# Sparse attention with its scores issued one unit sooner and its exponentials ahead of its copies, and a program's end cut in halves

### Which function is being tuned?

```python
def nsa_attention(q, k_cmp, v_cmp, k_slc, v_slc, k_win, v_win, gates):
    ...                                  # 8 query heads, 2 key/value heads, width 64
        p_c = masked_softmax(s_c, mask_c)      # compressed keys: 15 blocks
        o_c = jnp.einsum('bqkgn,bnkd->bqkgd', p_c.astype(v_cmp.dtype), v_cmp)
        ...
        p_s = masked_softmax(s_s, mask_s)      # selected blocks
        o_s = jnp.einsum('bqkgm,bqkmd->bqkgd', p_s.astype(v_sel.dtype), v_sel)
        ...
        p_w = masked_softmax(s_w, mask_w)      # window of 512
        o_w = jnp.einsum('bqkgw,bwkd->bqkgd', p_w.astype(v_w.dtype), v_w)
        return gc[..., 0:1] * o_c + gc[..., 1:2] * o_s + gc[..., 2:3] * o_w

def conformer_conv(u, conv_w, conv_b, ln_g, ln_b):   # 31 taps, 512 channels, on the same tokens
    a, g = jnp.split(u, 2, axis=-1)
    h = a * jax.nn.sigmoid(g)
    ...
    return jax.nn.silu(layer_norm(y, ln_g, ln_b))

def second_block(...):
    ...
        h = h + squared_relu_mlp(rmsnorm(h, mlp_norm[l]), mlp_w1[l], mlp_w2[l])
    return rmsnorm(h, final_norm)
```

### What was edited?

In the sparse attention TensorE issues the scores of unit i+1, where it issued those of unit i, ahead of the transposes of unit i-1 (`ahead_`). ScalarE takes the exponentials of a unit ahead of the copies of the unit before. The compressed keys are made one step sooner (ahead of the last half of the GLU product, and on VectorE at i = 0 and 1 where it was 1 and 2), and the second GLU product is moved into `early`. The factor `cvalid` is multiplied into the gates once for each token tile, and no longer in each unit of the compressed branch. At the program's end the last chunk of the last layer runs token tile by token tile and half by half (`down_final`); each token tile has its own mean and its own root on GpSimd, the gains are multiplied in apart from the root on GpSimd and VectorE, ScalarE scales one tile and a half, and the output leaves in three stores, one of them from ScalarE's queue.

```diff
@@ -494,7 +498,7 @@
             t_cmp.append((srcs, QT[0:HD, 6 + 2 * v:8 + 2 * v, :], None))
         ln_mean, ln_var = PS[:, 6, 0:S], PS[:, 6, 0:T]
         t_kc = ([kc_sb[0:NCMP, 0:2, :].rearrange("p g d -> p (g d)")], kcT[:, 0:NCMP].unsqueeze(1), None)
-        nsa_extras = {0: t_conv, 2: [t_kc]}
+        nsa_extras = {0: t_conv, 1: [t_kc]}
         MIX1_ORDER = ((0, 2), (1, 3))
         nsa_out = PS[:, 7, :].rearrange("p (g s) -> p g s", g=KV_HEADS)
         t_mix2, t_mix2_lo = (heads_batch(H, 0, P, 8, 0, dst) for dst in (HTh, HTl))
...
@@ -794,10 +798,11 @@
 
             sp.wait_ge(o_full, 24 + c.unit)
             sp.dma_start(MEM[:, 0, :], a["final_norm_2"].to_broadcast([P, D])).then_inc(fin_ld, 16)
-            for t in range(T):
-                sp.wait_ge(x_done, t + 1)
-                sp.dma_start(out[0, tok(t), :], H[:, t, :]).then_inc(out_st, 16)
-            sp.wait_ge(out_st, 16 * T)
+            sp.wait_ge(scaled, 1)
+            sp.dma_start(out[0, tok(0), :], H[:, 0, :]).then_inc(out_st, 16)
+            sp.wait_ge(x_done, 1)
+            sp.dma_start(out[0, tok(1), 512:D], H[:, 1, 512:D]).then_inc(out_st, 16)
+            sp.wait_ge(out_st, 16 * 3)
 
 
         CONST_OK = 7
...
@@ -868,7 +873,7 @@
                 power(T * HEADS, T * 2 * KV_HEADS)
                 pool.wait_ge(taps_out, 1)
                 power(2)
-                pool.wait_ge(lin_full, layer * LIN1 + 11)
+                pool.wait_ge(lin_full, layer * LIN1 + 12)
                 conv_weights(layer, CONV_ORDER)
                 power(T)
                 row_power(0)
...
@@ -885,7 +890,12 @@
                 row_power(0)
                 power(4, 12)
                 row_power(1, 0, 0)
-            row_power(0)
+            pool.wait_ge(x_add, 4 * 2 + 2)
+            pool.wait_ge(fin_ld, 16)
+            pool.tensor_tensor(H[:, 0, :], X[:, 0, :], MEM[:, 0, :], ALU.mult).then_inc(gained[0], 1)
+            for t in range(T):
+                pool.wait_ge(last_rs_in, t + 1)
+                pool.tensor_tensor(row_rs[:, 0, t:t + 1], mean_sq[:, 0, t:t + 1], mhalf[:], ALU.pow).then_inc(last_rs, 1)
 
 
         @block.tensor
...
@@ -1128,9 +1138,10 @@
 
                 def finish(before_turns=None, drained=None):
                     pe.wait_ge(lin_out, drained or c.lin)
+                    ahead_ = 1 if units[0]["end"][0] == "nsa" else 0
                     for i in range(1, n + 2):
-                        if 2 <= i < n:
-                            scores(i)
+                        if 2 <= i + ahead_ < n:
+                            scores(i + ahead_)
                         if (i, 0) in amid:
                             amid[i, 0]()
                         if i <= n:
...
@@ -1215,15 +1226,32 @@
                                 mm.then_inc(down_first, 1)
                             elif t == 1:
                                 mm.then_inc(w_half if half == 0 else down_done, 1)
-                                if half == 0 and turns:
+                                if half == 0:
                                     turn_tile(0)
+
+                def down_final(j):
+                    w = [None, None]
+                    for t in range(T):
+                        pe.wait_ge(hid_T, c.hid + 2 * j + t + 1)
+                        for n, half in ((n, half) for n in range(2) for half in range(2)):
+                            if (t, n) == (0, 0):
+                                w[half] = split_slot(piece(), 2, D)
+                            for i in range(2):
+                                k = 2 * half + i
+                                mm = product(PS[:, down_bank(t, n, c.lin), :], hTh[:, j % 2, k, tok(t)], hTl[:, j % 2, k, tok(t)], w[half],
+                                             (slice(None), i, slice(n * 512, n * 512 + 512)), False, k == 3)
+                            if half == 1 and t + n:
+                                mm.then_inc(down_done if (t, n) == (1, 1) else down_first, 1)
 
                 for j in range(chunks + 1):
                     if j < chunks:
                         hidden(j)
                     if 1 <= j < chunks:
                         down(j - 1)
-                down_last(chunks - 1)
+                if turns:
+                    down_last(chunks - 1)
+                else:
+                    down_final(chunks - 1)
                 c.hid += 2 * chunks
                 c.down += chunks
...
@@ -1550,18 +1579,17 @@
                 w = split_slot(piece(), HALF, n)
                 half_products(0, 0, w)
                 compress(cmp_bank)
+                banks.append(lin_bank())
                 half_products(0, 1, w).then_inc(w_half, 1)
                 rows()
                 turn(t_nsa)
                 w = split_slot(piece(), HALF, n)
-                kc_bank = lin_bank()
                 added(cmp_lin)
                 pe.matmul(PS[:, kc_bank, 256:316], hid_rows_sb, with_pos[:].rearrange("p v n -> p (v n)"), start=True,
                           stop=True).then_inc(turned, 1)
                 c.turn += 1
                 half_products(1, 0, w).then_inc(lin_full, 1)
                 begin()
-                half_products(1, 1, w).then_inc(lin_full, 1)
                 if layer == 0:
                     pe.wait_ge(const_ld, 16 * 5)
                 for v in range(2):
...
@@ -1569,7 +1597,8 @@
                         mm = pe.matmul(PS[0:NCMP, kc_bank, (2 * v + g) * HD:(2 * v + g + 1) * HD],
                                        hid[:, v, g * NCMP:(g + 1) * NCMP], cw2[:, layer, v, :], start=True, stop=True)
                 mm.then_inc(lin_full, 1)
-                finish({2: rows})
+                half_products(1, 1, w).then_inc(lin_full, 1)
+                finish({1: rows})
 
                 ln_done = c.lin
                 banks = [lin_bank() for _ in range(T)]
...
@@ -1807,6 +1836,15 @@
                         act.activation(dst, PS[0:dst.shape[0], 4 + x % 2, 0:cols_].rearrange(
                             "p (m s) -> p m s", m=dst.shape[1]), ACT.Copy).then_inc(pt_out, 1)
 
+                if units[0]["end"][0] == "nsa":
+                    for i in range(n + 1):
+                        if i < n:
+                            exps(i)
+                        if i >= 1:
+                            copies(i - 1)
+                        if i in meanwhile:
+                            meanwhile[i]()
+                    return
                 for i in range(n + 1):
                     if i >= 2:
                         copies(i - 1)
...
@@ -2029,7 +2067,7 @@
                 c.piece += 1
                 ahead()
                 turn(t_nsa)
-                c.lin += 2
+                c.lin += 1
                 act.wait_ge(turned, c.turn + 1)
                 act.activation(hid[:].rearrange("p v n -> p (v n)"), PS[:, 4 + c.lin % 4, 256:316],
                                ACT.Gelu_apprx_tanh).then_inc(turn_out, 1)
...
@@ -2042,8 +2080,9 @@
                     act.wait_ge(o_full, u0 + 6 * (j + 1))
                     act.activation(HTh[:, j:CC:2, :], nsa_out, ACT.Copy).then_inc(mix_hi, 1)
 
-                attention(nsa_units(), nsa_extras, {7: lambda: mix_of(0)},
-                          {1: lambda: take(kc_sb[0:NCMP, :, :].rearrange("p a b -> p (a b)"), rows=NCMP)})
+                take(kc_sb[0:NCMP, :, :].rearrange("p a b -> p (a b)"), rows=NCMP)
+                c.lin += 1
+                attention(nsa_units(), nsa_extras, {7: lambda: mix_of(0)})
                 c.lin += 3
                 mix_of(1)
                 act.wait_ge(lin_out, c.lin)
...
@@ -2151,6 +2190,14 @@
                 ahead()
                 add_out(col2(layer, "mlp", 8))
                 ffn(J2, False, col2(1, "attn", 8) if layer == 0 else None)
+            act.wait_ge(gained[0], 1)
+            act.wait_ge(last_rs, 1)
+            act.activation(H[:, 0, :], H[:, 0, :], ACT.Copy, scale=row_rs[:, 0, 0:1]).then_inc(scaled, 1)
+            act.wait_ge(gained[1], 1)
+            act.wait_ge(last_rs, 2)
+            act.activation(H[:, 1, 0:512], H[:, 1, 0:512], ACT.Copy, scale=row_rs[:, 0, 1:2]).then_inc(scaled, 1)
+            act.wait_ge(scaled, 2)
+            act.dma_start(out[0, tok(1), 0:512], H[:, 1, 0:512]).then_inc(out_st, 16)
 
 
         @block.vector
...
@@ -2353,8 +2400,6 @@
                     dve.wait_ge(p_ready, u + 1)
                     seq(dve.reciprocal(cf, sums[:, u % 4, 0:n]))
                     seq(dve.tensor_tensor(cf2, cf2, gates, ALU.mult))
-                    if br == 0:
-                        seq(dve.tensor_scalar(cf, cf, cvalid[:, un["t"]:un["t"] + 1], None, ALU.mult))
                     tile = SM[:, u % 2, 0:n, 0:kl]
                     dve.tensor_tensor(tile, tile, bc4(cf, kl), ALU.mult).then_inc(o_out, 1)
...
@@ -2379,6 +2424,8 @@
                 for i in range(count + 2):
                     if i < count:
                         mask(i)
+                    if i in early:
+                        early[i]()
```

(86 more changed lines are left out.)

### Where does the old version spend its time?

How to read it: one execution, slowest core, us unless ns; L and a number is a source line. 1 busy time by engine, 2 the same in 40 slices (tenths; PEclk the granted TensorE clock), 3 DMA queues, 4 the chain that set the end, 5 groups by cost and what they waited for, 6 DMA issues and landing times.

```text
span 2455.9 us, 32052 instructions
## 1 busy us (share of the span) xinstructions
PE 2374.0 (97%) x12122; PEld 1946.4 (79%) x12122; DVE 1725.2 (70%) x2105; ACT 1443.8 (59%) x1759; POOL 80.9 (3%) x85
## 2 busy tenths in 40 slices
PE   9789999879999999999999999999999999999998
PEld 7468888647888888888888888888878888887886
DVE  7455446637988888888888888857555465755554
ACT  6444444536777777777777777665544445554443
POOL 1100000200100000000000000000000000000000
PEclk9899999889999999999999999999999999999999
DMA  7426555324999999999999999724526542453551
GB/s 258 141 86 206 189 188 157 122 88 160 360 348 371 346 368 349 372 345 369 349 366 352 373 345 370 271 84 161 192 95 205 189 145 97 150 186 110 189 188 43
DMA packets 249560, 569.99 MB, mean 232 GB/s; under 512 B 9648, under 2 KB 20336, under 8 KB 249456
## 3 DMA queue, kind: packets, MB, share of 16 engines
q1 hardware_dynamic: 249456, 568.56, 65.8%
HBM read 562.82 MB, written 1.05 MB: 230 GB/s over the span
## 4 chain that ended last, share of the span: by engine, by line
PE 84%; issue 8%; DVE 4%; ACT 3%; DMA 0%; POOL 0%; SPq 0%; DVEq 0%; POOLq 0%; ACTq 0%
PE PS L912 24%; PE PS L914 23%; PE PS L913 23%; PE PS L1065 2%; PE PS L1077 1%; PE PS L1120 1%; PE PS L1516 1%; ACT SM L1788 1%; PE PS L1346 1%; PE PS L984 1%; PE PS L1103 1%; DVE SM L2359 1%; DVE HTl L2187 1%; DVE SM L2331 1%; PE PS L1009 1%
## 5 line engine op out<-in xcount | busy, mean ns | idle before, releaser
L2574 DVE TENSOR_TENSOR Wl<-ring,Wh 128x2048 fp32r<-128x2048 f32 x334 | 762.0, 2299 | 101.0 <-ACT Wh L1925 101.0
L1925 ACT ACTIVATE Wh<-ring 128x2048 fp32r<-128x2048 f32 x334 | 639.9, 1919 | 127.8 <-PE PS L914 127.8
L2180 DVE TENSOR_TENSOR Wl<-ring,Wh 128x2048 fp32r<-128x2048 f32 (+2 forms) x192 | 431.2, 2251 | 281.5 <-ACT Wh L1695 281.0
L1695 ACT ACTIVATE Wh<-ring 128x2048 fp32r<-128x2048 f32 (+2 forms) x192 | 361.6, 1890 | 234.9 <-PE PS L914 233.8
L912 PE MATMUL PS<-Wh,HTh 128*128 128x512 f32 (+3 forms) x1184 | 464.4, 392 | 4.7 <-DVE Wl L2180 2.4
L914 PE MATMUL PS<-Wh,HTl 128*128 128x512 f32 (+3 forms) x1184 | 456.4, 385 | 0.0
L913 PE MATMUL PS<-Wl,HTh 128*128 128x512 f32 (+3 forms) x1184 | 455.4, 385 | 0.0
L912 PE MATMUL PS<-Wh,xgh 128*128 128x512 f32 x896 | 354.4, 396 | 1.8 <-DVE Wl L2574 1.2
L914 PE MATMUL PS<-Wh,xgl 128*128 128x512 f32 x896 | 349.5, 390 | 0.0
L913 PE MATMUL PS<-Wl,xgh 128*128 128x512 f32 x896 | 348.9, 389 | 0.0
L912 PEld LDWEIGHTS PS<-Wh,HTh 128*128 128x128 f32 x1184 | 222.8, 188 | 51.0 <-issue 5.0
(11 more groups left out here) (336 smaller groups left out, 2455.6 us busy)
## 6 DMA issues: line engine op xcount, KB each, us to landing
ring<-in_moe_w_gate SPq DMA_DIRECT2D x112, 1024.0 KB, 6.8
ring<-in_moe_w_up SPq DMA_DIRECT2D x112, 1024.0 KB, 7.1
ring<-in_moe_w_down SPq DMA_DIRECT2D x112, 1024.0 KB, 6.8
ring<-in_mlp_w SPq DMA_DIRECT2D x64, 1024.0 KB, 5.2
ring<-in_w_in SPq DMA_DIRECT2D x27, 1024.0 KB, 5.3
ring<-in_w_out SPq DMA_DIRECT2D x16, 1024.0 KB, 7.2
ring<-in_cross_wkv SPq DMA_DIRECT2D x16, 1024.0 KB, 12.3
ring<-in_ffn_w_gate SPq DMA_DIRECT2D x14, 1024.0 KB, 5.1
```

Source lines behind the costliest of these rows:

```text
L1695: act.activation(Wh[:, i % SPLITS, 0:n], ring[:, r % RING, 0:n], ACT.Copy).then_inc(w_hi, 1)
L1925: act.activation(Wh[:, (base + i) % SPLITS, :], ring[:, (raw + i) % RING, :], ACT.Copy).then_inc(e_hi, 1)
L2180: dve.tensor_tensor(Wl[:, i % SPLITS, 0:n], ring[:, r % RING, 0:n], Wh[:, i % SPLITS, 0:n].bitcast(F32), ALU.subtract).then_inc(w_lo, 1)
L2574: dve.tensor_tensor(Wl[:, (base + i) % SPLITS, :], ring[:, (raw + i) % RING, :], Wh[:, (base + i) % SPLITS, :].bitcast(F32), ALU.subtract) ...
```

### What were the times without the change?

| what | before |
|---|---|
| time, median of 3 runs | 2457.86 us (2454.66 to 2465.47) |
| profiled execution: time, span | 2457.72 us, 2455.9 us |
| TensorE (PE) busy | 2374.0 us, 97% of the span |
| its weight loads (PEld) | 1946.4 us, 79% |
| VectorE (DVE) busy | 1725.2 us, 70% |
| ScalarE (ACT) busy | 1443.8 us, 59% |
| GpSimd (POOL) busy | 80.9 us, 3% |
| mean granted clock of TensorE | 0.988 |

### Faster or slower?

Run time went down by 1.3%.

| kernel | time, median | against before, 95% interval |
|---|---|---|
| before | 2457.37 us (2454.66 to 2465.47, 4 runs) | |
| changed | 2426.89 us (2421.23 to 2432.14, 4 runs) | 0.987 (0.9838 to 0.9902) |

What follows compares the result with a forecast made beforehand. The prediction took the sparse attention's units to run as one serial chain that leaves TensorE waiting, with TensorE bounding most units afterwards. It summed 24 us there and 3 us at the end to 27 us, forecasting 2431 us, range 2418 to 2447.

Steps and rivals of the forecast that it cites:

- short of work in the sparse attention: Layer 0's sparse attention: TensorE lacks work, not speed, busy 34.45 of the first 48 us at granted clock 0.86.
- waited for late scores: Sparse attention: VectorE weights a unit only after the next unit's mask, which waits 4.36 us for TensorE's late scores.
- a second link of the chain before: Sparse attention: ScalarE idles 5.57 us before a copy, only then takes the next exponentials; moving them cuts a link.
- 24 us would go in the attention: Both layers' sparse attention: 24 us of TensorE's 44.3 us of waits for VectorE's weighting are removed.
- the half to two thirds that was said: Share of TensorE's 44.3 us of waits for VectorE in the sparse attention counted as removed, 24 us.
- two waits at the first units of each layer: Sparse attention: the waits not removed stay at the first units and in the convolution's layer norm chain.
- the end would save 3 us: Program's end: VectorE's 6.3 us behind TensorE's last product shrink, so the last store starts 3 us sooner.
- The sum's own terms: Program's end: add halves to 0.65, one square of some 0.6 goes, gains and scales fall 2.48 to 0.6; given as 3.2 us.
- The way to the slower side: Sparse attention: exponentials of about 2 us ahead of each copy delay TensorE's values, about 2480 us; chance of slower 0.03.

### Why was the prediction right, and where it was not?

The main cause of the 30.5 us is that TensorE issues the scores of a unit one unit sooner. The changed kernel with that order kept and ScalarE's old order put back took 2436.5 us, with both orders put back 2456.0, and the kernel before 2457.8 on the same chip: 19.4 us from the scores. With the exponentials also ahead of the copies, as in the whole change, it took 2426.9 us, 9.6 less; with the exponentials ahead and TensorE's old order put back, 2461.2 us, no gain at all. The traces tell the same. The second column is the time of the two sparse attentions together, each from its first scores to the transposes of X behind it; the third is how long TensorE's transposes waited in them for VectorE's weighting.

| kernel | two attentions, us | waits, us |
|---|---|---|
| before | 205.1 | 44.3 |
| changed, both orders put back | 205.9 | 46.1 |
| changed, TensorE's old order (exponentials ahead alone) | 205.2 | 45.5 |
| changed, ScalarE's old order (scores ahead alone) | 186.7 | 25.1 |
| changed | 176.1 | 16.4 |

In the second and third rows 4.5 us of the waits are those of one group of transposes that began as the weighting ended, where the profile names no releaser.

- **That TensorE was short of work in the sparse attention** held: its busy time over the span is the same within 1.5 us, and the idle time went.
- **That the mask, and the weighting behind it, waited for late scores** held. VectorE's fixed order puts the mask of unit i ahead of the weighting of unit i-1, so late scores of one unit hold up the weights of another. In the middle of layer 0 the scores were issued at 94.26 us, mask and weighting ran behind them, and the transposes waited 2.31 us; with the scores a unit sooner the same transposes waited for nothing.
- **That ScalarE's order was a second link of the chain before** failed. It was read from ScalarE's idle 5.57 us ahead of a copy, and idle time of an engine off the chain proves nothing: the exponentials of that unit were done at 93.94 us, 1.6 us before VectorE took up its weighting, and moving them alone gained nothing. ScalarE's order is a second link only once the first is gone. In layer 0's attention VectorE waited 0.2 us in all for exponentials before, and 7.2 us, in 8 waits, with the scores ahead and the old order on ScalarE (1.38 of them in a unit of 256 keys). It is this new wait that the second reordering takes away, for 9.6 us.
- **That 24 us would go in the attention** was too low a term: it gave 29.4 us up to TensorE's last product. Of the 44.3 us of waits 27.9 went, 63%, which is within the half to two thirds that was said, at the upper side of it; and TensorE's waits for ScalarE's copies fell from 4.9 to 2.5 us over the span, which the sum had left out. What is left is two waits at the first units of each layer (2.9 and 2.9 us in layer 0), as forecast, one in the middle (1.2) and one by the layer norm of the convolution (1.5). During the first of these waits in layer 0 GpSimd is writing the convolution's weights: the weighting took 2.36 us there and a 128x4 product ahead of it 1.10, where the same steps later took 0.69 and 0.17. How much of that wait would be left without GpSimd beside it was not tried.
- **That the end would save 3 us** was too high: it saved 1.2 us (9.5 us from the last product to the end of the span before, 8.3 after). The sum's own terms add up to 3.1 us, not to the 3.2 that it gives, which changes little. It took each square at its 0.6 us, but the change put a 2.89 us multiplication on GpSimd beside one of them, and it took 2.87 us. With that multiplication cut to 8 columns the end was 7.1 us long, a saving of 2.4. The rest of the miss is in small terms: in that kernel the root on GpSimd took 0.93 us (0.69 before), the last multiplication 0.75 where 0.6 was counted, and from VectorE's end to the end of the span there were 3.4 us (3.15 before).
- **The way to the slower side**, that exponentials ahead of the copies would delay the values, did not come: the waits for copies fell, and in the changed kernel a copy at 89.61 us began 0.03 us behind the end of the transposes it reads.

The rows of the kernel before that show ScalarE's exponentials done (first) before VectorE takes up their weighting (second):

```profile
93.75 0.19 ACT L1788 ACTIVATION_READ_ACCUMULATOR SM<-SM,nb 128x1 f32 x1
...
95.50 0.17 DVE L2354 RECIPROCAL coef<-sums 128x4 f32<-128x4 f32 x1
```

The two errors of size, in the attention and at the end, had opposite signs, 5 us too little and 2 us too much, and so it is in part luck that the total of 2431 us came as near as 4 us to 2426.9.

The slowing of VectorE beside GpSimd is a rule of the Trainium skill. "SBUF — State Buffer", section "SBUF: two separate sides", says that the port pair the two share is an exclusive lock: a VectorE instruction with two inputs in SBUF and a GpSimd instruction that reads SBUF shut each other out for the whole instruction. The trace of the changed kernel's end agrees with that rule: GpSimd's multiplication ends at 2415.97, and the square, which reads X twice and was issued at 2413.65, ends 0.55 us later; with 8 columns on GpSimd it took 0.69 us.

### What carries over to other kernels?

Where each engine has a fixed order, look at which instruction of another unit stands ahead of the late one: here the weights of unit i-1 were late because of the scores of unit i. Engines idle at the same time don't tell which of them is the link; the one whose consumer has a wait on it is, and a second reordering may be worth nothing alone and 10 us behind the first. And count what a piece of work moved to GpSimd does to VectorE's instructions beside it, even where GpSimd itself has time.

### What did the runs show of the hardware?

Two runs of the same attention differ by the granted clock of TensorE. From the first scores of layer 0 to the transposes of X behind it the changed kernel took 86.1 us, and 89.0 in the kernel that differs from it only in its last microseconds (GpSimd's multiplication cut to 8 columns). In layer 1 it was the other way round, 90.0 and 87.2 us, so that both layers together took 176.1 and 176.2: 3 us in one attention of one trace is not yet an effect of a change. The windows of the first kernel and then of the second, in a stretch of layer 0 in which TensorE is busy throughout:

```profile
86.00:96.00 10.00, 10.00 (x151) 6.50 (x153) 4.71 (x28) 6.06 (x26) 0.00 (x0) 1.00 0.96 314
```

```profile
86.00:96.00 10.00, 10.00 (x109) 5.70 (x108) 3.73 (x17) 3.94 (x17) 0.00 (x0) 0.69 0.93 304
```

At a granted clock of 0.69 TensorE ran 109 matmuls where it ran 151 at 1.00. The clock also took back a part of the gain in layer 0. Around the last values of the attention (132.61 us) the changed kernel runs at half the clock, 1.2 in place of 2.4 GHz, for some microseconds, and behind its last values (149.69) the kernel before had the full clock:

```profile
130.00:135.00 5.00, 5.00 (x24) 3.08 (x23) 1.75 (x2) 1.79 (x3) 0.00 (x0) 0.50 0.00 0
```

```profile
150.00:155.00 5.00, 5.00 (x28) 3.78 (x23) 3.67 (x9) 4.58 (x7) 0.00 (x0) 1.00 0.01 2
```

From the start of the last values to the transposes of X there are 18.9 us in the changed kernel and 17.25 before, so 1.7 us of the 16.7 us saved up to those values were given back (0.85 us in layer 1). The fall itself stands in both traces around the variance of the layer norm, after a stretch in which TensorE was idle for part of the time (busy for 3.48 of the 5 us from 120 to 125 in the changed kernel, for 3.32 of the 5 us from 140 to 145 before). In windows of 1 us the clock is below full from 126 to 137 in the changed kernel and from 145 to 149 before; why it lasts longer in the changed kernel is open.
